# Stick-breaking attention: a running product by scan, with queries on partitions

## The diff under test

The queries now lie on partitions: a unit is one head, one tile of 128 queries and 512 keys, and a head has 4 units for its later tile of queries and 2 for its earlier one, 48 units in all. TensorE makes the scores, with a mask of up to 512 columns added by a matmul in 4 of 6 units; ScalarE takes sigmoid(-z) and sigmoid(z) from PSUM; VectorE runs the product of sigmoid(-z) along the row from the last key to the first, carried from unit to unit; GpSimd multiplies it with sigmoid(z); TensorE turns the weights in four 128x128 blocks; ScalarE copies them out as the high part and VectorE subtracts for the low part; TensorE multiplies both parts with the values in one matmul of 256 columns per block. Keys are loaded one head at a time into four slots, values two heads at a time (2 MB) into two slots, and the loads run on into the latent phase with the same slots. The exp, the logarithm, the cap, the split of the logarithms and the triangular matmuls are gone.

In the cut below the removed lines, which are in the kernel above, are left out as well.

```diff
+KEY_RING = 4
+VALUE_RING = 2
+def head_keys(R, L, h):
+    r = h % KEY_RING
+    return R["wk"][r][:, 0:SEQ] if r < 2 else L["kv"][:, r - 2, :]
+def load_head_keys(eng, W, R, L, h):
+    eng.dma_start(head_keys(R, L, h).bitcast(F32), W["k"][h]).then_inc(R["k_loaded"][h % KEY_RING], 16)
+def load_pair_values(eng, W, R, L, pair):
+    side, at = pair // 4, pair % 4
+    source = W["v"][side][:, at * 2 * P:(at + 1) * 2 * P].rearrange("(b p) n -> p b n", p=P)
+    eng.dma_start(L["vpair"][:, pair % VALUE_RING, :, :].bitcast(F32), source).then_inc(R["v_loaded"][pair % VALUE_RING], 16)
...
+    KEEP, SCAN, MUL, TURN, HIGH, LOW, VALUES, Y_LOW = 1, 2, 3, 4, 5, 5, 6, 7
+    Z_BANKS, KEEP_RING, SIG_RING, W_RING, SPLIT_RING = 3, 3, 4, 3, 3
+    T_BANKS = 3
...
+    UNITS = [(h, tile, j) for h in range(HEADS) for tile in (1, 0) for j in range(2 * tile + 1, -1, -1)]
+    PER_HEAD = 6
+    N = len(UNITS)
...
+        mask = s.sb("mask", [P, HALF], F32R)
+        keep = s.sb("keep", [P, KEEP_RING, TG])
+        sig = s.sb("sig", [P, SIG_RING, TG])
+        left = s.sb("left", [P, 2, SEQ + 1])
+        w = s.sb("w", [P, W_RING, TG])
+        split = s.sb("split", [P, SPLIT_RING, 4, 2, P], F32R)
+        y_low = s.sb("y_low", [HD, 2, 2, P])
+        y_sum = s.sb("y_sum", [HD, 2, 2, P])
...
+        def masked(n):
+            _, tile, j = UNITS[n]
+            return j // 2 == tile
...
+            def load_keys(h):
+                if h >= KEY_RING:
+                    sp.wait_ge(z_done, (h - KEY_RING + 1) * PER_HEAD)
+                load_head_keys(sp, W, R, L, h)
+            def load_values(pair):
+                if pair >= VALUE_RING:
+                    sp.wait_ge(pv_done, 2 * (pair - VALUE_RING + 1) * PER_HEAD)
+                load_pair_values(sp, W, R, L, pair)
             load_values(0)
+            load_keys(2)
+            load_keys(3)
             load_values(1)
...
+            sp.dma_start(L["krot"][0:3 * ROPE, :].bitcast(F32), W["rot"]).then_inc(l_loaded, 16)
+            for part in range(3):
+                rows = W["qr"][part // 2].rearrange("(h p) q -> p h q", p=ROPE)
+                sp.dma_start(L["mq_r"][part * ROPE:(part + 1) * ROPE, :, :].bitcast(F32), rows).then_inc(l_loaded, 16)
+            sp.dma_start(L["mq"][:, :, :].bitcast(F32), W["q"][HEADS:2 * HEADS].rearrange("h p t -> p h t")).then_inc(l_loaded, 16)
+            load_keys(4)
+            load_keys(5)
+            load_values(2)
+            load_keys(6)
+            load_keys(7)
             for i in range(2):
                 sp.dma_start(F["down_raw"][:, i, :, :], output_rows(T, i)).then_inc(wo_loaded, 16)
...
+            load_values(3)
+            load_keys(HEADS)
+            load_keys(HEADS + 1)
+            load_values(4)
...
+                n = k - HIGH
                 if 0 <= n < N:
...
+                    act.wait_ge(turned, n + 1)
+                    at_least(act, pv_done, n - SPLIT_RING + 1)
+                    nc.scalar.activation(split[:, n % SPLIT_RING, :, 0, :], ps_t[:, n % T_BANKS, :, :], ACT.Copy).then_inc(high_made, 1)
+                n = k - KEEP
                 if 0 <= n < N:
...
+                    act.wait_ge(z_done, n + 1)
+                    at_least(act, left_made, n - KEEP_RING + 1)
+                    nc.scalar.activation(keep[:, n % KEEP_RING, :], ps_z[:, n % Z_BANKS, :], ACT.Sigmoid, scale=-SB_SCALE).then_inc(keep_made, 1)
+                    at_least(act, w_made, n - SIG_RING + 1)
+                    nc.scalar.activation(sig[:, n % SIG_RING, :], ps_z[:, n % Z_BANKS, :], ACT.Sigmoid, scale=SB_SCALE).then_inc(sig_made, 1)
+                h = last_of_head(k, Y_LOW)
+                if h is not None:
+                    act.wait_ge(pv_done, (h + 1) * PER_HEAD)
+                    at_least(act, y_sum_made, h)
+                    nc.scalar.activation(y_low[:, :, :, :], ps_y[HD:P, h % 2, :, :, :], ACT.Copy).then_inc(y_low_made, 1)
...
+            dve.wait_ge(ones_made, 1)
+            for k in range(N + Y_LOW + 1):
+                n = k - SCAN
                 if 0 <= n < N:
...
+                    _, tile, j = UNITS[n]
+                    at, end = j * TG, (j + 1) * TG
+                    dve.wait_ge(keep_made, n + 1)
+                    at_least(dve, left_made, n)
+                    at_least(dve, w_made, n - PER_HEAD + 2)
+                    kept = keep[:, n % KEEP_RING, :][:, ::-1]
+                    nc.vector.tensor_tensor_scan(left[:, 1 - tile, at:end][:, ::-1], kept, kept, left[:, 1 - tile, end:end + 1], ALU.mult, ALU.bypass).then_inc(left_made, 1)
+                n = k - LOW
                 if 0 <= n < N:
...
+                    dve.wait_ge(high_made, n + 1)
+                    nc.vector.tensor_tensor(split[:, n % SPLIT_RING, :, 1, :], ps_t[:, n % T_BANKS, :, :], split[:, n % SPLIT_RING, :, 0, :].bitcast(F32), ALU.subtract).then_inc(low_made, 1)
+                h = last_of_head(k, Y_LOW)
+                if h is not None:
+                    dve.wait_ge(y_low_made, h + 1)
+                    nc.vector.tensor_tensor(y_sum[:, :, :, :], ps_y[0:HD, h % 2, :, :, :], y_low[:, :, :, :], ALU.add).then_inc(y_sum_made, 1)
+                    dve.wait_ge(y_sum_made, h + 1)
+                    to = R["y"][(h % 2) * HD:(h % 2 + 1) * HD, h // 2, :].rearrange("p (a b) -> p a b", a=2)
+                    nc.vector.tensor_tensor(to, y_sum[:, :, 0, :], y_sum[:, :, 1, :], ALU.add).then_inc(y_made, 1)
...
         @block.gpsimd
         def _(pool):
             nc.gpsimd.memset(zeros[:, :].bitcast(F32), 0.0).then_inc(zeros_made, 1)
...
+            nc.gpsimd.memset(left[:, 0, SEQ:SEQ + 1], 1.0)
+            nc.gpsimd.memset(left[:, 1, HALF:HALF + 1], 1.0).then_inc(ones_made, 1)
+            for n in range(N):
+                _, tile, j = UNITS[n]
+                pool.wait_ge(sig_made, n + 1)
+                pool.wait_ge(left_made, n + 1)
+                if n < 2:
+                    pool.wait_ge(mask_made, 1)
+                at_least(pool, turned, n - W_RING + 1)
+                nc.gpsimd.tensor_tensor(w[:, n % W_RING, :], sig[:, n % SIG_RING, :], left[:, 1 - tile, j * TG + 1:(j + 1) * TG + 1], ALU.mult).then_inc(w_made, 1)
         @block.tensor
         def _(pe):
             def scores(n):
...
+                h, tile, j = UNITS[n]
+                pe.wait_ge(k_loaded[h % KEY_RING], 16 * (h // KEY_RING + 1))
+                at_least(pe, sig_made, n - Z_BANKS + 1)
+                out = ps_z[:, n % Z_BANKS, :]
+                key = head_keys(R, L, h)[:, j * TG:(j + 1) * TG]
+                for part in range(2):
+                    query = sq[:, h, part * OWN + tile * P:part * OWN + (tile + 1) * P]
+                    mm = pe.matmul(out, query, key, start=part == 0, stop=part == 1 and not masked(n))
+                if masked(n):
+                    mm = pe.matmul(out, ident[:, :], mask[:, j % 2 * TG:(j % 2 + 1) * TG], start=False, stop=True)
+                mm.then_inc(z_done, 1)
+            def turn(n):
+                pe.wait_ge(w_made, n + 1)
+                at_least(pe, low_made, n - T_BANKS + 1)
+                for b in range(4):
+                    mm = pe.transpose(ps_t[:, n % T_BANKS, b, :], w[:, n % W_RING, b * P:(b + 1) * P], R["ident"][:, :])
+                mm.then_inc(turned, 1)
             def values(n):
...
+                h, tile, j = UNITS[n]
+                pe.wait_ge(low_made, n + 1)
+                if n % PER_HEAD == 0:
+                    at_least(pe, y_made, h - 1)
+                    pe.wait_ge(v_loaded[h // 2 % VALUE_RING], 16 * (h // 2 // VALUE_RING + 1))
+                out = ps_y[:, h % 2, tile, :, :]
+                for b in range(4):
+                    value = L["vpair"][:, h // 2 % VALUE_RING, 4 * j + b, (h % 2) * P:(h % 2 + 1) * P]
+                    first, last = j == 2 * tile + 1 and b == 0, j == 0 and b == 3
+                    mm = pe.matmul(out, value, split[:, n % SPLIT_RING, b, :, :], start=first, stop=last, skip_group_check=True)
                 mm.then_inc(pv_done, 1)
```

More of the change, by code:

```diff
@@ L515, in _ @@
                 sp.wait_ge(keys_stored[i], 16 * (NG * 4 + 2))
-            for i in range(2):
-                load_stick_keys(sp, W, R, i)
+            for h in range(2):
+                load_head_keys(sp, W, R, None, h)
             sp.wait_ge(job_done, OWN_G * JOBS + OPAIR)
@@ L965, in phase_stick_breaking @@
 def phase_stick_breaking(nc, T, W, R, L, F):
-    KV_RING = 2
+    KEEP, SCAN, MUL, TURN, HIGH, LOW, VALUES, Y_LOW = 1, 2, 3, 4, 5, 5, 6, 7
+    Z_BANKS, KEEP_RING, SIG_RING, W_RING, SPLIT_RING = 3, 3, 4, 3, 3
+    T_BANKS = 3
     WARM_FIRST, WARM_STEP = 8, 2
[L980 to L985, removed]
@@ L986, in phase_stick_breaking @@
-    N = len(CH)
+    UNITS = [(h, tile, j) for h in range(HEADS) for tile in (1, 0) for j in range(2 * tile + 1, -1, -1)]
+    PER_HEAD = 6
+    N = len(UNITS)
+    HALF = SEQ // 2
     with Scope(nc, "s") as s:
-        vslot = L["kv"][:, :, :].rearrange("p a (b n) -> p a b n", b=4)
         sq = R["hq"]
```

(133 more changed lines are left out.)

55 lines of the change are left out of this document (6 added, 49 removed).

## The computation

```python
def stick_breaking_block(q_blk, k_pre, v_pre, q_start):
    # A[t,s] = sigmoid(z_ts) * prod_{s<j<t} (1 - sigmoid(z_tj)), computed in log space
    z = jnp.einsum('bqhd,bkhd->bhqk', q_blk, k_pre).astype(jnp.float32) * (SB_HEAD_DIM ** -0.5)
    strict = s_idx[None, :] < t_idx[:, None]
    log_keep = jnp.where(strict, jax.nn.log_sigmoid(-z), 0.0)
    log_later = lax.cumsum(log_keep, axis=3, reverse=True) - log_keep
    w = jnp.where(strict, jnp.exp(jax.nn.log_sigmoid(z) + log_later), 0.0)
    return jnp.einsum('bhqk,bkhd->bqhd', w.astype(v_pre.dtype), v_pre)
```

## The kernel as it stood

| | before |
|---|---|
| timed, median of 3 runs | 965.55 us (965.14 to 965.99) |
| profiled execution, slowest core | span 974.1 us (cores 949.4 to 974.1 us) |
| TensorE matmul busy | 833.4 us, 86% of the span |
| VectorE busy | 567.5 us, 58% |
| ScalarE busy | 406.2 us, 42% |
| GpSimd busy | 317.4 us, 33% |
| costliest GpSimd groups of the phase | L1169 54.0 us, L1165 49.9 us, x64 each |
| DMA | 171.24 MB, mean 176 GB/s |

### One profiled run, no edit

One profiled execution on the slowest core, in us unless ns is written; L12 is line 12 of the kernel. 1 busy time (PEld: TensorE's weight loads), 2 busy tenths in 40 slices (PEclk: granted clock), 3 DMA queues, 4 the chain that ended last, 5 costly groups with the idle time before them and its releaser, 6 DMA issues. The chain is left out here.

```text
span 974.1 us, 15724 instructions; the slowest of 8 cores (949.4 to 974.1 us)
## 1 busy us (share of the span) xinstructions
PE 833.4 (86%) x4718; PEld 729.5 (75%) x4718; DVE 567.5 (58%) x965; ACT 406.2 (42%) x766; POOL 317.4 (33%) x237
## 2 busy tenths in 40 slices
PE   3579899999999998674997986899987598999993
PEld 3568689888887986574886974688875497999992
DVE  4644882556368365444499897777746535333335
ACT  1144241125124214443675672566643453555540
POOL 0156121014012104530288686000017666334420
PEclk9999987888889999787999997999979698999997
DMA  8854895668477577776485460953049455566601
GB/s 257 275 142 145 222 268 151 130 186 232 112 160 244 141 202 224 230 229 236 141 234 178 154 220 17 299 195 113 2 132 290 157 163 165 158 191 195 193 2 43
DMA packets 89250, 171.24 MB, mean 176 GB/s; under 512 B 4144, under 2 KB 47184, under 8 KB 88016
## 3 DMA queue, kind: packets, MB, share of 16 engines
q1 hardware_dynamic: 89168, 170.24, 59.0%
HBM read 129.06 MB, written 41.16 MB: 175 GB/s over the span
## 5 line engine op out<-in xcount | busy, mean ns | idle before, releaser
L1596 POOL TENSOR_TENSOR f_up_l<-f_up_raw,f_up_h 128x2048 fp32r<-128x2048 f32 x16 | 74.6, 4666 | 89.4 <-ACT f_up_h L1550 89.4
L660 POOL TENSOR_TENSOR r_hq<-k_h_f,k_h_h 128x512 fp32r<-128x512 f32 (+1 forms) x40 | 48.8, 1232 | 93.0 <-ACT k_h_h L554 92.7
L1672 DVE TENSOR_TENSOR f_a_l<-f_act,f_a_h 128x256 fp32r<-128x256 f32 x32 | 29.7, 932 | 83.8 <-ACT f_a_h L1584 83.7
L106 PE MATMUL f_ps_u<-r_wk,f_up_h 128*128 128x256 f32 x256 | 73.0, 285 | 0.1
L107 PE MATMUL f_ps_u<-r_wk,f_up_l 128*128 128x256 f32 x256 | 72.8, 284 | 0.0
L108 PE MATMUL f_ps_u<-r_wk,f_up_h 128*128 128x256 f32 x256 | 72.8, 284 | 0.0
L1635 DVE TENSOR_TENSOR f_down_l<-r_down_raw,f_down_h 128x2048 fp32r<-128x2048 f32 x18 | 47.9, 2658 | 39.3 <-ACT f_down_h L1555 39.3
L660 POOL TENSOR_TENSOR k_lat_l<-k_h_f,k_lat_h 128x512 fp32r<-128x512 f32 (+1 forms) x11 | 12.2, 1134 | 163.7 <-ACT k_lat_h L554 163.7
L106 PE MATMUL k_ps<-k_h_h,k_wk_h 128*128 128x512 f32 (+1 forms) x160 | 61.9, 387 | 1.2 <-POOL r_hq L660 1.1
L107 PE MATMUL k_ps<-k_h_h,k_wk_l 128*128 128x512 f32 (+1 forms) x160 | 61.7, 386 | 0.0
L108 PE MATMUL k_ps<-r_hq,k_wk_h 128*128 128x512 f32 (+1 forms) x160 | 61.7, 386 | 0.0
(11 more groups left out here) (267 smaller groups left out, 2551.8 us busy)
## 6 DMA issues: line engine op xcount, KB each, us to landing
a_raw<-w_ada SPq DMA_DIRECT2D x32, 512.0 KB, 5.7
k_scratch<-k_keys SPq DMA_DIRECT2D x32, 512.0 KB, 5.4
v_scratch<-k_vals SPq DMA_DIRECT2D x32, 512.0 KB, 5.3
f_up_raw<-w_up SPq DMA_DIRECT2D x16, 1024.0 KB, 6.0
r_down_raw<-w_down SPq DMA_DIRECT2D x16, 1024.0 KB, 5.1
r_wk<-k_scratch SPq DMA_DIRECT2D x12, 1024.0 KB, 7.2
a_x<-x SPq DMA_DIRECT2D x16, 512.0 KB, 9.4
b_raw<-w_ada SPq DMA_DIRECT2D x8, 1024.0 KB, 21.1
```

What stands on the lines that cost most here:

```text
L106: pe.matmul(out, wh, xh, start=first, stop=False)
L660: nc.gpsimd.tensor_tensor(low_of(g, k), h_f[:, read(g, k) % F_RING, 0:columns_of(g)], high_of(g, k).bitcast(F32), ALU.subtract).then_inc(t ...
L1596: nc.gpsimd.tensor_tensor(up_l[:, i % SLOTS, :, :], up_raw[:, i % SLOTS, :, :], up_h[:, i % SLOTS, :, :].bitcast(F32), ALU.subtract).then_ ...
L1672: nc.vector.tensor_tensor(a_l[:, f % 3, :], act2[:, f % 2, :], a_h[:, f % 3, :].bitcast(F32), ALU.subtract).then_inc(al_made, 1)
```

## On the chip

Run time went down by 1.5%.

| | before | after |
|---|---|---|
| timed, median | 965.77 us (965.14 to 966.04, 4 runs) | 951.78 us |
| ratio | | 0.9847, 95% interval 0.9816 to 0.9878 |
| profiled execution, slowest core | 974.1 us | 949.3 us |

The account below looks back on a forecast made before the run. Scan and multiply taking turns were to bound the stage: 48 units at 2.39 us are 115 us, plus about 10 filling and draining and 2 at the start, 127 instead of 139.5; kernel 953 us, 80% range 934 to 968.

Parts of the forecast that it names:

- The unit's price: New stick-breaking stage, time per unit: no engine's own sum above 2.1 us, 2.39 us if scan and multiply take turns.
- scan and multiply would take turns: VectorE's scan and GpSimd's multiply, both between SBUF tiles: 1.1 + 1.29 = 2.39 us a unit; otherwise 2.0 us.
- the stretching: VectorE operations between SBUF tiles lengthen beside GpSimd: 256 columns cost 932 ns, 512 from PSUM 690.
- a scan of 1.1: VectorE's scan per unit, bounded by one to two subtract-like operations, 0.7 to 1.4 us; 1.1 us in the sum.
- a multiply of 1.29 us: GpSimd's multiply of 512 columns per unit, priced at 1.29 us by its subtract of that size.
- one price for all units: New stick-breaking stage: 48 units at 2.39 us each, 115 us.
- 2 us for the larger mask: Start of the stick-breaking stage: a larger mask load and its copy delay it by 2 us.
- Filling and draining: Ends of the stick-breaking stage: filling and draining seven late steps, about 10 us beside the units.
- 12.5 us less, 953 us: Stick-breaking stage 127 us instead of 139.5, all on the path; the kernel goes from 965.6 to 953 us.
- the profiled span and the timed run would move alike: Whole kernel: profiled span and timed run both change by the stage's saving, 12.5 us.
- The way to a slower kernel: Scan, subtract, multiply in one line: 2.8 us a unit at the mean, stage 146, kernel 972 us; slower overall 0.14.
- TensorE's price of 1.8 us a unit: TensorE's matmuls and transposes per unit, taken as 1.8 us from the latent stage's 1.9 us a step.

## Looking back

### Why the prediction was right, and where its steps were off

**What the gain is.** The kernel went from 965.8 to 951.8 us because the stick-breaking stage went from 141.7 to 124.6 us at the median core. VectorE and GpSimd, which hold each other up, set the pace of the new stage, and that of the old one where its chunks are wide: there VectorE was busy for all 20 us from 500 us. With GpSimd's two subtracts cut to half their width, VectorE's cast of the weights, untouched by that, fell from a median of 872 to 304 ns, the old stage to 119.2 us and the old kernel to 945.0 us. Before, the two engines spent 131 and 104 us on the stage, GpSimd in two groups of 64 operations (54.0 + 49.9 us) and VectorE in four:

```profile
L1148 DVE CAST s_w_h<-s_w_f 128x32 fp32r<-128x32 f32 (+15 forms) x64 | 47.1, 738 | 0.0
...
L1143 DVE CAST s_sp_h<-s_sp_f 128x32 fp32r<-128x32 f32 (+15 forms) x64 | 28.6, 446 | 0.0
L1138 DVE TENSOR_SCALAR s_zc<-s_ps_z 128x32 f32<-128x32 f32 (+15 forms) x64 | 27.8, 435 | 8.8 <-PE s_ps_z L1188 6.7 <-ACT l_krot L1093 0.7 <-DVE s_t_f L1133 0.6
...
L1133 DVE TENSOR_TENSOR s_t_f<-s_zc,s_ps_c 128x32 f32<-128x32 f32 (+15 forms) x64 | 27.5, 429 | 7.1 <-PE s_ps_c L1194 6.9
```

After, they have two operations and one per unit, 113 and 60 us in sum: VectorE's sum fell by 18 us and the stage by 17. That fewer shared passes win, although every pass now covers 24,576 columns where it covered 17,408, is read from these sums; no run changed the number of passes alone. TensorE had a share as well. Where the old chunks are narrow it was the full engine, busy 19.93 of 20 us with VectorE at 16.55 (bounds, length, TensorE, its weight loads, VectorE, ScalarE, GpSimd, clock, DMA):

```profile
480.00:500.00 20.00, 19.93 (x171) 19.59 (x170) 16.55 (x52) 15.47 (x39) 13.85 (x24) 1.00 0.51 148
```

In the new stage it is busy 14.06 of the 20 us from 500 us. How much of the 17 us came from relieving it there is not separated by any run.

**The unit's price.** The forecast said that no engine alone would set the pace, but that scan and multiply would take turns at 2.39 us a unit. The trace shows 2.38 us in four of every six steps once the first ten are past. With only half of the multiply the period fell to 1.92 us and the kernel to 934.3 us, with VectorE's work unchanged; with an elementwise multiply in place of the scan it fell to 1.85 us and the kernel to 924.6 us. Both operations are therefore on the path. No semaphore makes the scan wait for the multiply that it stands beside; the program asks only for that of five units back. The Trainium skill, "SBUF — State Buffer", section "Who interferes with whom", states that a VectorE instruction with two SBUF inputs contends with a GpSimd instruction that reads SBUF, and calls the pair of ports that the two share an exclusive lock. The trace agrees: a scan of 1.27 us alone took 1.87 us beside a multiply of 1.09 us. The forecast had argued the stretching from a mean, 932 ns for a subtract of 256 columns on VectorE; its records run from 412 to 4,748 ns with a median of 427, so most were not stretched and a few stood for microseconds. The conclusion held, but that row is no price.

**The parts of it were not as summed.** The forecast added a scan of 1.1 and a multiply of 1.29 us. The multiply takes 1.09 us, 0.2 less than the GpSimd subtract of the same width by which it was priced. That subtract took 1.28 us also where VectorE was reading PSUM (at 135.68 us in the old kernel), so the difference lies in the operation and not in a stretch. In place of those 0.2 us came a step that the forecast did not have: 0.2 us from the scan's end until GpSimd starts. The scan, bounded from an ordinary operation's 0.69 us to twice that, takes 1.27 us when nothing is beside it, of which 0.18 pass beside the multiply. So 1.09 from the multiply's end to the scan's, 0.2 and 1.09 make 2.38; that it meets the forecast's 2.39 is luck, as the errors cancelled. An elementwise multiply over the same operands, also backwards, takes 0.68 us. So the scan as an operation is the cost and not the direction. The Trainium skill, "DVE: opcode table, instruction layouts, handler registers and perf-mode slots", section "Datapath and trigger behaviour", states that the built-in scan runs at half throughput. The two durations agree with it: their ratio is 1.9, with each one's fixed part in it.

**The pace is not one number.** The forecast had one price for all units. In the first ten steps GpSimd had a unit in hand, its multiplies stand end to end, and a unit took 1.97 us. When VectorE turned to the two sums that close the first head, GpSimd caught up; from then on each multiply waited for its scan, came 0.2 us late, just while VectorE subtracted, and the next scan stood until it was done. Nothing in the program brings the unit in hand back. With one added wait per head, by which GpSimd lets one more scan pass before it multiplies, it came back, and the kernel took 941.4 us. VectorE's scan and subtract by themselves, with no multiply beside the scan, take 1.78 us a step; the contention costs 0.6 us over that at the slower pace and 0.2 at the quicker.

**The start.** The forecast charged 2 us for the larger mask. The rows after show that the mask (512 KB) is asked for at 449.24 and lands before the table load at 455.12, 5.9 us, where the old constants took 3.0; the copies behind it, one of 1,024 columns among them, end 1.3 us after their start, where the old ones took 0.9:

```profile
449.24 0.33 SPq L1024 DMA_DIRECT2D s_w<-sb_mask  x1
...
455.12 1.28 ACT L1065 ACT_TABLE_LOAD   x1 [10.09 <-DMA s_w<-sb_mask]
...
456.63 1.04 ACT L1066 ACTIVATE s_mask<-s_w 128x1024 fp32r<-128x1024 f32 x1
```

On the profiled core the first score came 9.1 us after the phase's start, not 6.0, 3.2 us more; over the cores the median went from 6.0 to 7.6 us. The size of the term was right at the median and too small on the slowest core.

**Filling and draining.** Forecast at about 10 us beside the 48 units. The first scan starts 2.3 us after the first score, and from the last scan's start (573.1 us) to the last sum it is 8.5 us: 10.8 us, with the last unit in it.

**What the sum gave.** Forecast: 12.5 us less, 953 us. Measured: the stage 17.1 us shorter at the median core, 1.6 us given back at the start, 14 us on the clock. The forecast stage was 125 us long without the start (48 units of 2.39 us and 10 us), and measured 123.2 us. Here luck had a part. From the first scan's start to the last one's, 47 steps took 112.4 us, 2.39 us each, but the steps are not alike: the ten quick ones took 19.4 us, 4.4 less than at 2.38, and the other 37 took 93.1 us, 5.0 more, as the two sums at a head's end lengthen their step (3.5 to 3.8 us) by more than the quick step behind it (1.78 us) gives back. The forecast had neither term, and the two cancel. What is left of the difference, 1.5 us, is the last unit, which the forecast counted beside filling and draining.

The forecast also said that the profiled span and the timed run would move alike. They did not: the span fell by 24.8 us and the timed run by 14.0, since the slowest core of the profile before had its first score 20.7 us behind the median core's. The way to a slower kernel (all three operations in one line, 2.8 us a unit) did not come about: the subtract, which reads PSUM, ran beside the multiply at its usual 0.66 us. TensorE's price of 1.8 us a unit was not put to a test by itself; it is busy 14.06 of 20 us at 2.38 us a unit, which is 1.67 us a unit, and at a period of 1.85 us it still kept up.

### What to carry to other kernels

When VectorE operations with both inputs in SBUF, or casts, run beside GpSimd, cost the two as one resource. Add their durations and the time between the end of one and the start of the other, and count on a little less: here 1.27 + 1.09 us gave 2.38 with the 0.2 us until GpSimd starts, and 1.97 without. Each engine's own sum (1.78 us for VectorE here) is only the lower bound of the period. The exchange of many narrow passes for few full ones paid here even with 40% more columns, as many of the passes that left were those of the contended pair. Where two engines take turns, look at whether the second is queued when the first ends or is woken by it; a unit in hand was worth 0.4 us of 2.4 here, and a small wait in the right place restored it for part of each head.

### What the runs showed that was not expected

- Two stable paces for the same instructions, 1.97 and 2.38 us a unit, and a switch between them by two short VectorE operations. A kernel with an added wait was 10 us faster than the one without it.
- A record's duration on either engine includes the time it stands for the other: the same multiply reads 1.09 us in one pace and about 2.0 us in the other, the same scan 1.27, 1.47 or 1.87 us.
- The old kernel would have gained more (965.9 to 945.0 us) from half of GpSimd's subtracts than it did from the whole change, though that edit leaves work out.
